# The end of a mixture-of-experts kernel: token sums started beside the last expert, three of eight by TensorE

## What was changed

- The last block's product is no longer evacuated and scattered. VectorE adds it straight from PSUM, times a weight, in the block's own row order (`row_sum`), to rows of X2 (stored to `x2_d` in the router stage, gathered by index) and to the tokens' other expert rows (gathered from `y_d`).
- The tile sums thus need only the scatters of all blocks but the last; their loads wait for `NS_BLK` scatters besides the extra blocks'. `YL` has its own room for every tile.
- Tokens of the last expert get an index out of bounds in the tile scatters, so that those skip them; a ninth scatter writes them.
- The sums of tiles 2, 4 and 6 are made by TensorE in float32, as identity times X2 plus two products with diagonal matrices of weights that ScalarE makes. VectorE makes the other five, and all nine normalizations.
- All nine outputs (eight tiles and the last block's rows) are stored by GpSimd's indirect scatters; GpSimd multiplies no rows.
- The weights are transposed by TensorE and stored to `wts_d`; VectorE makes the index tables beside the overflow table. The warm-up products before the last ranks go from 12 to 22.

The core of the diff (declarations and a wait or two are left out):

```diff
+        x2_d, wts_d = dram("x2_d", [SEQ, D]), dram("wts_d", [2 * SEQ, 1])
...
-        YL = [(late if t < 3 else ring_gu)[:, 2 * (t % 3):2 * (t % 3) + 2, :]
-              for t in range(TT - 2)]
-        YL += [ring_dn[:, 0:2, :], ring_dn[:, 2:4, :]]
-        FSQ = late[:, 6, :]
-        x3_ready, dev3, inv3, scaled, o_early, o_ready, out_done = map(
-            sem, ("x3_ready", "dev3", "inv3", "scaled", "o_early", "o_ready", "out_done"))
+        YL = [late[:, 2 * t:2 * t + 2, :] for t in range(3)]
+        YL += [ring_gu[:, 2 * t:2 * t + 2, :] for t in range(4)] + [ring_dn[:, 0:2, :]]
+        DIAG = ring_dn[:, 2, 0:6 * P].rearrange("p (n c) -> p n c", c=P)
+        FSQ, ROW_X, ROW_Y = late[:, 6, :], XBS[0], XBS[1]
+        ORDER = [0, 1, TT, 2, 3, 4, 5, 6, 7]
+        BY_PE = (2, 4, 6)
+        PE_BANK = {2: 2, 4: 0, 6: 2}
+        ON_DVE = [t for t in ORDER if t not in BY_PE]
+        x2_out, x2_from = z_out, 16 * (TT - 1)
+        wts_out, wts_from = scr_out, 32
+        row_in, row_from = xb_in[0], 16 * (NE // 2)
+        wt_ready, wt_mm, wt_done = wr_ready, nm_mm, dg_ready
+        diag_act, diag_from, sum_mm, sum_from = x2t1, TT, cnt_mm, 1
+        x3_ready, dev3, o_ready, out_done = map(
+            sem, ("x3_ready", "dev3", "o_ready", "out_done"))
...
+                sp.wait_ge(x2_done, t + 1)
+                sp.dma_start(x2_d[P * t:P * (t + 1), :], X2[:, t, :]).then_inc(x2_out, 16)
...
+            sp.wait_ge(wt_done, 2)
+            sp.dma_start(wts_d.rearrange("(r p) o -> r (p o)", p=P), r_wt[0:2 * TT, :]
+                         ).then_inc(wts_out, 16)
...
-            sp.wait_ge(y_out, n_over * 16 + NE * 16)
+            sp.wait_ge(wts_out, wts_from + 16)
+            sp.wait_ge(row_in, row_from + 16 * 4)
+            sp.wait_ge(y_out, n_over * 16 + NS_BLK * 16)
             for t in range(TT):
+                if 3 <= t < 7:
+                    sp.wait_ge(lo_made, n_over * CH + (FINAL_AT + (KD if t < 5 else KD + KT)))
+                elif t == 7:
+                    sp.wait_ge(lo_made, n_over * CH + (FINAL_AT + 3 * KD + 2))
                 sp.dma_start(YL[t], y_d.rearrange("(k t p) d -> t p k d", p=P, k=2)[t]
                              ).then_inc(x_in[t], 16)
-            for t in range(TT):
-                if t < TT // 2:
-                    sp.wait_ge(o_early, t + 1)
-                else:
-                    sp.wait_ge(o_ready, t - TT // 2 + 1)
-                sp.dma_start(a["out"][t], X2[:, t, :]).then_inc(out_done, 16)
-            sp.wait_ge(out_done, 16 * TT)
+            sp.wait_ge(out_done, 16 * (TT + 1))
...
-            keep_warm(12, 4)
+            keep_warm(22, 4)
...
+            pe.wait_ge(wt_ready, 2)
+            pe.transpose(ps[0:2 * TT, 7, P:2 * P], wts[:, :, :].rearrange("p k t -> p (k t)"),
+                         ident[:, :]).then_inc(wt_mm, 1)
...
+            def token_sum(t):
+                n, bank = BY_PE.index(t), PE_BANK[t]
+                pe.wait_ge(x_in[t], 16 * 3)
+                pe.wait_ge(diag_act, diag_from + 2 * n + 2)
+                if n == 2:
+                    pe.wait_ge(o_ready, ORDER.index(BY_PE[0]) + 1)
+                for h in range(2):
+                    cols = slice(h * 512, (h + 1) * 512)
+                    pe.matmul(ps[:, bank + h, :], ident[:, :], X2[:, t, cols], start=True,
+                              stop=False)
+                    for k in range(2):
+                        mm = pe.matmul(ps[:, bank + h, :], DIAG[:, 2 * n + k, :],
+                                       YL[t][:, k, cols], start=False, stop=(k == 1))
+                mm.then_inc(sum_mm, 1)
+            for t in BY_PE:
+                token_sum(t)
...
-            rows_out(last, at + 4 * KD)
-
-            for t in range(TT):
-                act.wait_ge(x3_ready, t + 1)
-                st.link(act.activation(FSQ, X2[:, t, :], ACT.Square,
-                                       accum_out=stat[:, 4, t:t + 1]))
-                if t % 4 == 3:
-                    half = slice(t - 3, t + 1)
-                    link(act, act.activation(stat[:, 5, half], stat[:, 4, half], ACT.Sqrt,
-                                             bias=eps[:, 0:1], scale=1.0 / D), dev3, t // 4 + 1)
-                if t == 3:
-                    act.wait_ge(inv3, 1)
-                if 3 <= t < 7:
-                    act.activation(X2[:, t - 3, :], X2[:, t - 3, :], ACT.Copy,
-                                   scale=stat[:, 6, t - 3:t - 2]).then_inc(scaled, 1)
+            act.wait_ge(lo_made, at + 4 * KD)
+            for n, t in enumerate(BY_PE):
+                for k in range(2):
+                    act.activation(DIAG[:, 2 * n + k, :], ident[:, :], ACT.Copy,
+                                   scale=wts[:, k, t:t + 1]).then_inc(diag_act, 1)
+            for t in ORDER:
+                if t in BY_PE:
+                    act.wait_ge(sum_mm, sum_from + BY_PE.index(t) + 1)
+                    rows = pair(PE_BANK[t])
+                else:
+                    act.wait_ge(x3_ready, ON_DVE.index(t) + 1)
+                    rows = X2[:, t, :] if t < TT else ROW_X
+                st.link(act.activation(FSQ, rows, ACT.Square, accum_out=stat[:, 4, t:t + 1]))
+                act.activation(stat[:, 5, t:t + 1], stat[:, 4, t:t + 1], ACT.Sqrt,
+                               bias=eps[:, 0:1], scale=1.0 / D).then_inc(dev3, 1)
...
+                st.link(dve.scalar_tensor_tensor(r_fin, r_g, 0.0, r_M[:, :, :, NE - 1].rearrange(
+                    "p t k -> p (t k)"), ALU.is_equal, ALU.mult))
+                fin = r_fin.rearrange("p (t k) -> p t k", k=2)
+                st.link(dve.tensor_tensor(r_half[:, 0:TT], fin[:, :, 0], fin[:, :, 1], ALU.add))
+                st.link(dve.scalar_tensor_tensor(r_half[:, 0:TT], r_half[:, 0:TT], 8192.0,
+                                                 r_rid[:, :, 0], ALU.mult, ALU.add))
+                st.link(dve.tensor_scalar(idx_t[:, :], r_half[:, 0:TT], 8192.0, None, ALU.add))
...
+                own = ps[:, 7, 2 * NE:2 * NE + 16]
+                st.link(dve.tensor_scalar(r_half, own, SEQ - 8192.0, -2.0 * SEQ, ALU.is_ge,
+                                          ALU.mult))
+                st.link(dve.scalar_tensor_tensor(tab_o[:, :], own, SEQ + 8192.0, r_half, ALU.add,
+                                                 ALU.add))
+                dve.tensor_copy(r_wt[0:2 * TT, :], ps[0:2 * TT, 7, P:2 * P]).then_inc(wt_done, 1)
...
+            dve.wait_ge(x2_out, x2_from + 16 * TT)
+            def token_sum(t):
                 dve.wait_ge(x_in[t], 16 * 3)
                 for k in range(2):
                     ins = dve.scalar_tensor_tensor(X2[:, t, :], YL[t][:, k, :],
@@ -1742,15 +1805,36 @@
                         st.link(ins)
                     else:
                         ins.then_inc(x3_ready, 1)
-                if t == 3 or t == TT - 1:
-                    half = slice(t - 3, t + 1)
-                    dve.wait_ge(dev3, t // 4 + 1)
-                    link(dve, dve.reciprocal(stat[:, 6, half], stat[:, 5, half]), inv3,
-                         t // 4 + 1)
-            for t in range(TT // 2, TT):
-                dve.scalar_tensor_tensor(X2[:, t, :], X2[:, t, :], stat[:, 6, t:t + 1],
-                                         nrow[:, D:2 * D], ALU.mult, ALU.mult
-                                         ).then_inc(o_ready, 1)
+            def row_sum():
+                dve.wait_ge(row_in, row_from + 16 * 5)
+                st.link(dve.scalar_tensor_tensor(ROW_X, ROW_Y, row_w[:, 1:2], ROW_X, ALU.mult,
+                                                 ALU.add))
+                dve.wait_ge(ch_used, at + 4 * KD)
+                dve.scalar_tensor_tensor(ROW_X, pair(5), row_w[:, 0:1], ROW_X, ALU.mult, ALU.add
+                                         ).then_inc(x3_ready, 1)
+            def normalized(n):
+                t = ORDER[n]
+                dve.wait_ge(dev3, n + 1)
+                st.link(dve.reciprocal(stat[:, 6, t:t + 1], stat[:, 5, t:t + 1]))
+                out = X2[:, t, :] if t < TT else ROW_X
+                dve.scalar_tensor_tensor(out, pair(PE_BANK[t]) if t in BY_PE else out,
+                                         stat[:, 6, t:t + 1], nrow[:, D:2 * D],
+                                         ALU.mult, ALU.mult).then_inc(o_ready, 1)
+            token_sum(0)
+            token_sum(1)
+            normalized(0)
+            row_sum()
+            normalized(1)
+            for n in (1, 2, 3):
+                token_sum(2 * n + 1)
+                normalized(2 * n)
+                normalized(2 * n + 1)
+            normalized(TT)
...
-            for b in range(NS_BLK - 2, NS_BLK + 1):
-                scatter(n_over + b)
+            def last_rows(col, out, source, count):
+                pool.indirect_dma_start(
+                    out=out, out_offset=None, in_=source,
+                    in_offset=bass.IndirectOffsetOnAxis(ap=idx_f[:, col:col + 1], axis=0),
```

(56 more changed lines are left out.)

## The program it belongs to

```python
h = rms_norm(x, norm_ffn)                 # x here is the mixer's output plus its input ("X2")
# every token has 2 experts; row_tok and row_w give token and weight of every row
xb = xt[row_tok].reshape(n_blocks, MOE_BLOCK, d)
def expert_block(args):
    xi, e = args
    hid = jax.nn.silu(xi @ w_gate[e]) * (xi @ w_up[e])
    return hid @ w_down[e]
yb = lax.map(expert_block, (xb, blk_expert)).reshape(n_rows, d)
out = jnp.zeros_like(xt).at[row_tok].add(yb * row_w[:, None])
return rms_norm(x + out, final_norm)      # y * rsqrt(mean(y*y) + eps) * w
```

## The kernel as it stood

| what | value |
|---|---|
| time, median of 3 | 1471.06 us |
| the profiled execution's own time | 1472.54 us |
| its span | 1470.0 us |
| granted TensorE clock, mean | 0.973 |
| PE busy | 1387.1 us, 94% |
| DVE busy | 1000.2 us, 68% |
| ACT busy | 787.5 us, 54% |
| POOL busy | 538.4 us, 37% |
| chain that ended last, by engine | PE 85%, DVE 7%, POOL 3%, ACT 2% |

### Its profile

How to read it: one execution, slowest core, us unless ns; L and a number is a source line. 1 busy time by engine, 2 the same in 40 slices (tenths; PEclk the granted TensorE clock), 3 DMA queues, 4 the chain that set the end, 5 groups by cost and what they waited for, 6 DMA issues and landing times.

```text
span 1470.0 us, 20218 instructions
## 1 busy us (share of the span) xinstructions
PE 1387.1 (94%) x6700; PEld 1147.8 (78%) x6700; DVE 1000.2 (68%) x1085; ACT 787.5 (54%) x854; POOL 538.4 (37%) x474
## 2 busy tenths in 40 slices
PE   8999999999999999899998899999999999999950
PEld 7888888888888787678787788888888888888840
DVE  6443333665556756831277899999998999989947
ACT  5342223455344556300024478888888888888834
POOL 1434445665557655966400212111112211121102
PEclk9999999999999999999999999999999999999975
DMA  4112111333223333433312699999999999999846
GB/s 171 51 54 77 46 51 58 108 108 111 83 76 100 97 105 143 165 93 106 129 58 76 241 366 390 375 378 378 377 372 391 383 394 379 394 383 387 327 156 263
DMA packets 99400, 308.73 MB, mean 210 GB/s; under 512 B 15504, under 2 KB 17424, under 8 KB 99216
## 3 DMA queue, kind: packets, MB, share of 16 engines
q1 hardware_dynamic: 89840, 291.17, 54.7%
q0 software_dynamic: 9504, 16.80, 3.1%
HBM read 293.10 MB, written 32.64 MB: 222 GB/s over the span
## 4 chain that ended last, share of the span: by engine, by line
PE 85%; DVE 7%; POOL 3%; ACT 2%; issue 1%; DMA 1%; DVEq 0%; SPq 0%; POOLq 0%; ACTq 0%
PE ps L921 37%; PE ps L582 28%; PE ps L751 8%; PE ps L910 2%; DVE X L1738 2%; PE ps L697 2%; PE ps L706 2%; POOL M L1807 1%; PE ps L941 1%; POOL GH L1782 1%; PE ps L833 1%; PE ps L684 1%; PE ps L677 1%; POOL GL L1784 1%; PE ps L595 1%
## 5 line engine op out<-in xcount | busy, mean ns | idle before, releaser
L1782 POOL TENSOR_TENSOR GH<-raw,ones 128x512 fp32r<-128x512 f32 x106 | 131.9, 1245 | 297.5 <-PE ps L582 254.4
L582 PE MATMUL ps<-XH,GH 128*128 128x512 f32 x656 | 206.9, 395 | 0.4 <-DVE T L1419 0.4
L582 PE MATMUL ps<-XL,GH 128*128 128x512 f32 x656 | 203.6, 389 | 0.0
L582 PE MATMUL ps<-XH,GL 128*128 128x512 f32 x656 | 203.4, 389 | 0.0
L1784 POOL TENSOR_TENSOR GL<-raw,GH 128x512 fp32r<-128x512 f32 x106 | 156.5, 1477 | 8.3
L1674 DVE TENSOR_TENSOR split_c<-ring_gu,split_c 128x1024 fp32r<-128x1024 f32 x132 | 155.2, 1217 | 0.0
L582 PEld LDWEIGHTS ps<-XH,GL 128*128 128x128 f32 x656 | 123.1, 188 | 25.9
L582 PEld LDWEIGHTS ps<-XL,GH 128*128 128x128 f32 x656 | 123.1, 188 | 25.9
L582 PEld LDWEIGHTS ps<-XH,GH 128*128 128x128 f32 x656 | 121.3, 188 | 26.7 <-issue 1.7
L921 PE MATMUL ps<-split_c,XTH 128*128 128x512 f32 x528 | 141.2, 389 | 0.0
L1166 ACT ACTIVATE split_c<-ring_gu 128x1024 fp32r<-128x1024 f32 x132 | 131.9, 1051 | 0.3 <-PE ps L921 0.3
(11 more groups left out here) (287 smaller groups left out, 2920.0 us busy)
## 6 DMA issues: line engine op xcount, KB each, us to landing
ring_gu<-in_moe SPq DMA_DIRECT2D x264, 512.0 KB, 5.7
ring_dn<-in_moe SPq DMA_DIRECT2D x132, 512.0 KB, 6.4
raw<-in_win SPq DMA_DIRECT2D x82, 256.0 KB, 2.6
T<-acs_d SPq DMA_DIRECT2D x16, 512.0 KB, 5.5
raw<-in_wout SPq DMA_DIRECT2D x32, 256.0 KB, 2.7
T<-in_x SPq DMA_DIRECT2D x8, 512.0 KB, 7.4
X<-in_x SPq DMA_DIRECT2D x8, 512.0 KB, 4.3
h_d<-M SPq DMA_DIRECT2D x8, 512.0 KB, 2.6
```

What stands on the lines that cost most here:

```text
L582: mm = pe.matmul(ps[:, bank + h, :], wp[:, w, col], x[:, kk, h * 512:(h + 1) * 512], start=(kk == 0 and n == 0), stop=(kk == KT - 1 and n ...
L1782: st.link(pool.tensor_tensor(hi, raw[:, r, :], one.to_broadcast([P, GR]), ALU.mult))
```

## Forecast, written ahead of the run

The prediction took the tail as decisive, with VectorE its bound: tail 21 us less, plus 1 us ahead of it, is 20 us less than 1471, so 1451 us, range 1445 to 1460.

## On the chip

| | before | after |
|---|---|---|
| time, median | 1470.24 us (4 runs, 1467.97 to 1471.57) | 1455.41 us (4 runs, 1454.85 to 1457.68) |
| profiled execution's own time | 1472.54 us | 1455.93 us |
| its span | 1470.0 us | 1454.1 us |
| VectorE's first tile sum starts | 1429.72 us | 1413.74 us |
| VectorE's last normalization ends | 1466.43 us | 1442.61 us |

The account below looks back on a forecast made before the run.

Parts of the forecast that it names:

- The start: loads once the last scatter but one has landed, 16 us earlier, first sum at about 1414: Tail: that scatter, issued at 1404.62, lands at 1408.8; first summands at about 1414, 16 us earlier than before.
- VectorE bounds the tail, 30 us to 1444: Tail: five sums (13 us), the row sum (2.6 us) and nine normalizations (14 us) take VectorE 30 us, to 1444.
- forecast 1431 to 1435: Tail: eight 1 MB loads, about 22 us before, end near 1431 to 1435 with stores between them and don't bind.
- TensorE's sum of a tile, 5.2 us: Tail: 12 records of about 0.43 us at full clock, 5.2 us a tile, from 1419 to about 1435.
- The feared half clock: Tail: if TensorE's clock fell to half, its three sums would last until 1450 and the end be near 1457.
- Nine indirect stores might slow VectorE as GpSimd's multiplications did: Tail, strongest way to slower: GpSimd's issuing makes VectorE's 30 us into 53, time 1474 us; chance of slower 0.03.
- The end, 1.9 us of issue and 3 us to land and end: After VectorE's 1444: the last indirect store adds 1.9 us of issue and some 3 us, ending at 1449.
- 1 us of loss ahead of the tail, nothing for the longer warm-up: Before the tail: small index and weight operations may cost 1 us; warm-up in a TensorE wait counts nothing.

## Afterwards

### Why the prediction was right on the whole, and 4 us too low

The change took 14.8 us off (1470.24 to 1455.41 us, ratio 0.9899). The main cause is that the token sums begin 16.0 us earlier, since they wait for the scatter of the last block but one and no longer for the last block's; with only the start of their loads put back behind the last product the kernel took 1467.49 us, 12.1 us more, which is the 11.8 us by which the loads then started later. The other 4 us are the last block's evacuation and scatter, read from the trace before and not from a run. The second is TensorE's share of the sums, worth 7 to 8 us: with all tile sums by VectorE the kernel took 1463.22 us. Against both stands a loss of 7.9 us at the very end: GpSimd, which now waits for the last store, ends last, and the DRAIN instruction with which its queue closes takes 6.5 us more. With the last four of nine stores plain and issued by SyncE (and the last expert's contribution missing in those four tiles) the kernel took 1446.74 us.

- **The start: loads once the last scatter but one has landed, 16 us earlier, first sum at about 1414: right.** Measured 1413.74, 16.0 us earlier. The last scatter but one landed 3.43 us after its issue at 1404.89, and the first load took 5.3 us.
- **VectorE bounds the tail, 30 us to 1444: right.** Measured 28.9 us, to 1442.61. Adding TensorE's three sums to VectorE's work made it 36.1 us and the kernel 7.8 us slower, so the loads weren't the bound. They were close to it: the last landed at 1435.8 (forecast 1431 to 1435), VectorE waited 0.4 us for it and TensorE 1.4 us for the one before.
- **TensorE's sum of a tile, 5.2 us: right.** Two halves of 2.57 us. The feared half clock did not come: the granted clock was 0.55 from 1413 to 1418 in the last product, which follows waits of 1.9 and 1.5 us for VectorE, but 1.00 from 1418 to 1438 with TensorE busy for 18.1 of the 20 us.
- **Nine indirect stores might slow VectorE as GpSimd's multiplications did: this did not happen.** All VectorE sums took 1.28 us beside them, where the multiplications had stretched single ones to 3.4 us. The Trainium skill, "GPSIMD Engine Reference", section 1 (Specifications), says that GpSimd's way to SBUF is shared with VectorE and contends with VectorE instructions that read two SBUF inputs. The trace before agrees for the multiplications (up to 3436 ns in place of 1284); the trace after shows that issuing indirect stores did not do the same (1276 to 1285 ns).
- **The end, 1.9 us of issue and 3 us to land and end: this is the step that failed.** The prediction took the cost from a scatter ahead of the tail, where nothing waits for the program's end. Measured from VectorE's last operation to the end of the span: 11.5 us against a forecast of 4.9. The store itself came out as forecast, landed 4.6 us behind VectorE. What was put at nothing is GpSimd's own end behind it, the DRAIN of 6.5 us (1447.4 to 1453.9), in which no engine counts as busy and no DMA engine moves anything. With all tiles stored plainly by SyncE the same stretch was 3.1 us, before the change 3.6 us. The term was thus 6.6 us too small. The total was only 4.4 us too low because VectorE was done at 1442.61, where 1444 and 1 us for the stage ahead had been allowed: the errors partly cancelled, which is luck.
- **1 us of loss ahead of the tail, nothing for the longer warm-up: too much by less than 1 us.** Measured a lag of 0.2 us at 1391. The first gathered rows were turned 2.3 us earlier, but that lead had shrunk to 0.6 us two blocks later and was gone before the tail. Which part of the change gave it was not tried.

The Trainium skill, "Perfetto Trace Analysis", section "DMA Instruction — SWDGE (GPSIMD)", says that the profiled end of such an instruction is the end of descriptor generation and not of the movement. The trace agrees: the last store's instruction ended at 1444.75, its bytes moved until shortly before 1447. The end of the span at 1454.1 lies beyond both, behind GpSimd's DRAIN.

### What to carry to other kernels

When a last stage waits for all partial results, look for the one that comes last and handle it apart, so that the rest can start behind the last but one: the gain is the shift of the start (here 12.1 us lost again when 11.8 us of it were put back), if the engine that bounds the stage gets no more work than before. Once a stage is bound by one engine and an idle one can take part of its work even slowly (here 5.1 us for what VectorE does in 2.6), the idle one's time costs little or nothing. And read the stretch between the last busy row and the end of the span, queue records included: see which engine's program ends last, and let GpSimd's end 6.5 us or more before the others'. How to do so here with the right output was not tried: a plain store of a tile writes the rows of the last expert's tokens without its contribution.

### What the runs showed of the hardware

- GpSimd's closing DRAIN took 6.53 us in the three kernels whose last store was its own, 6.20 us with five of its stores early, and 5.5 us beyond its last multiplication in the kernel before. Where GpSimd ended last, the span ended 10.3 to 10.4 us behind the issue of its last indirect store, some 7 us of that after the last bytes moved; with plain stores by SyncE last, it ended 3.1 us after VectorE's last operation and under 1 us after the last bytes.
- TensorE's granted clock was 0.55 in the last `down` product from 1413 to 1418, and 1.00 from there to 1438 (TensorE busy 18.1 of the 20 us, mostly with float32 products), which the prediction had held for uncertain.
- Indirect stores issued by GpSimd took 0.98 to 1.72 us each and left VectorE's sums at 1.28 us.
